# SwiGLU values of the experts transposed on VectorE in 32x32 blocks, and the down-projection cut to match

**Profile.** The page is one execution under the profiler, slowest core; times in us unless marked ns, Lnnn a source line. Parts: engine busy times, 40 slices in busy tenths (PEclk is TensorE's granted clock), DMA queues, the critical chain, the costliest instruction groups (busy, mean ns, idle before and its releaser), DMA issues.

```text
span 1090.5 us, 22341 instructions
## 1 busy us (share of the span) xinstructions
PE 1044.9 (96%) x9946; PEld 671.3 (62%) x9946; DVE 296.1 (27%) x509; ACT 264.0 (24%) x451; POOL 39.9 (4%) x50
## 2 busy tenths in 40 slices
PE   8999999999999999999999999999879999999884
PEld 6887888888788855564344567763224468865221
DVE  5777555554577651100000100100000100010101
ACT  6645544443564331001001001001001000100002
POOL 1200000000002000001000010001000001001000
PEclk9999999999999989999999999999999999999898
DMA  9964556555424459999999999999999999999993
GB/s 348 385 217 154 192 173 259 186 193 193 155 109 177 160 214 384 335 357 397 427 426 427 425 346 426 427 325 427 427 429 426 428 332 425 427 369 379 429 424 137
DMA packets 72468, 351.07 MB, mean 322 GB/s; under 512 B 5438, under 2 KB 30238, under 8 KB 46992
## 3 DMA queue, kind: packets, MB, share of 16 engines
q1 hardware_dynamic: 69872, 341.16, 80.5%
q0 software_dynamic: 2096, 7.82, 1.9%
q10 hardware_dynamic: 400, 0.63, 0.2%
HBM read 346.27 MB, written 6.03 MB: 323 GB/s over the span
## 4 chain that ended last, share of the span: by engine, by line
PE 82%; DMA 12%; DVE 3%; issue 1%; ACT 1%; DVEq 0%; ACTq 0%; SPq 0%
PE psum L1456 79%; DMA ring<-in_exp_w_up 6%; PE psum L1453 3%; DMA ring<-in_exp_w_gate 3%; DMA ring<-in_exp_w_down 3%; DVE w_lo L545 1%; DMA bucket_sb<-const_buckets 1%; DVE prob L1159 1%; DVE xg_lo L1337 0%; DVE aT_lo L1049 0%; DVE x_sb L1062 0%; DVE psums L1151 0%; DVE proj L1192 0%; DVE proj L1109 0%; ACT L894 0%
## 5 line engine op out<-in xcount | busy, mean ns | idle before, releaser
L1456 PE MATMUL psum<-ring,tok_b 128*32 128x320 f32 (+1 forms) x2304 | 174.8, 465 | 2.3 <-DVE tok_b L1299 2.3
L1456 PE MATMUL psum<-w_hi,aT_hi 128*128 128x512 f32 (+1 forms) x400 | 155.0, 390 | 3.1 <-DVE aT_lo L1049 2.9
L545 DVE TENSOR_TENSOR w_lo<-raw,w_hi 128x1024 fp32r<-128x1024 f32 x118 | 145.2, 1238 | 44.8 <-PE psum L1456 43.8
L1456 PEld LDWEIGHTS psum<-ring,tok_b 128*32 128x32 f32 x2304 | 122.4, 111 | 52.7 <-issue 20.9
L1456 PE MATMUL psum<-w_hi,aT_lo 128*128 128x512 f32 (+1 forms) x400 | 152.3, 384 | 0.0
L1456 PE MATMUL psum<-ring,heH 128*32 128x256 f32 x2640 | 147.5, 382 | 1.3 <-issue 1.3
L536 ACT ACTIVATE w_hi<-raw 128x1024 fp32r<-128x1024 f32 x118 | 124.0, 1059 | 87.6 <-PE psum L1456 86.3
L1456 PE MATMUL psum<-ring,tok_s 128*64 128x512 f32 (+1 forms) x576 | 122.5, 578 | 14.2 <-DMA ring<-in_exp_w_up 12.0
L1456 PEld LDWEIGHTS psum<-ring,heH 128*32 128x32 f32 x2640 | 87.5, 111 | 57.8 <-issue 4.6
L1419 DVE SCALAR_TENSOR_TENSOR hidH<-psum,info_e,hidH 128x384 f32<-128x384 f32 (+1 forms) x30 | 17.0, 584 | 368.3 <-PE psum L1456 368.0
L1456 PE MATMUL psum<-ring,tok_a 128*32 128x384 f32 (+1 forms) x1536 | 114.4, 460 | 0.7 <-DMA ring<-in_exp_w_gate 0.6
(11 more groups left out here) (237 smaller groups left out, 646.0 us busy)
## 6 DMA issues: line engine op xcount, KB each, us to landing
ring<-in_exp_w_gate SPq DMA_DIRECT2D x64, 1408.0 KB, 29.6
ring<-in_exp_w_up SPq DMA_DIRECT2D x64, 1408.0 KB, 32.0
ring<-in_exp_w_down SPq DMA_DIRECT2D x44, 1024.0 KB, 30.6
ring<-in_exp_w_down SPq DMA_DIRECT2D x26, 1536.0 KB, 31.8
raw<-in_w_in SPq DMA_DIRECT2D x17, 1024.0 KB, 6.5
raw<-in_ffn_w_gate SPq DMA_DIRECT2D x22, 512.0 KB, 3.7
raw<-in_ffn_w_up SPq DMA_DIRECT2D x22, 512.0 KB, 4.7
raw<-in_ffn_w_down SPq DMA_DIRECT2D x11, 1024.0 KB, 4.8
```

The lines of the kernel that those rows point to most:

```text
L545: eng.tensor_tensor(low_slot(p), raw_piece(front_slot(p // 2), p % 2), high_slot(p).bitcast(F32), ALU.subtract).then_inc(lo_vec, 1)
L1456: return pe.matmul(dst, a, b, start=start, stop=stop, skip_group_check=True)
```

**Timings so far.**

| What | Value |
| --- | --- |
| median of 3 runs | 1090.97 us (1089.01 to 1093.04) |
| profiled execution, span in the trace | 1092.61 us, 1090.5 us |
| TensorE matmul busy | 1044.9 us (96%) |
| VectorE, ScalarE busy | 296.1 us (27%), 264.0 us (24%) |
| moved by DMA | 351.07 MB, mean 322 GB/s |
| granted TensorE clock | 0.986 |

**Reference program.**

```python
def swiglu(h, w_gate, w_up, w_down):
    return (jax.nn.silu(h @ w_gate) * (h @ w_up)) @ w_down

def moe_swiglu(h, router_w, w_gate, w_up, w_down):
    logits = (h @ router_w).astype(f32)
    top_val, top_idx = lax.top_k(logits, TOP_K)
    top_w = jax.nn.softmax(top_val, axis=-1)
    gates = jnp.sum(jax.nn.one_hot(top_idx, N_EXPERTS, dtype=f32) * top_w[..., None], axis=-2)
    y = jnp.zeros_like(h)
    for e in range(N_EXPERTS):
        y = y + gates[..., e:e + 1].astype(h.dtype) * swiglu(h, w_gate[e], w_up[e], w_down[e])
    return y
```

**Change tried.** VectorE's own transpose, which works within 32x32 blocks, takes the place of the identity matmuls and of ScalarE's copies. Strip j of 32 partitions then holds 32 rows of D_FF block j, so a down K-tile takes 32 rows of each of the four blocks, and a down load has four runs of rows; every expert has 8 down units (6 of 3 K-tiles, 2 of 2) in place of 9 or 10. Light experts use the heavy form with 2 groups of 32. The banks rotate from expert to expert, and the last expert's spreading takes 16 matmuls in place of 4.

```diff
-H_PARTS = [(0, 384), (384, 320)]
-H_DOWN = [(0, j, 3) for j in range(4)] + [(1, j, 2) for j in range(4)] + [(2, 0, 2)]
-S_REGIONS = [(0, 512), (512, 512), (1024, 384)]
+GROUPS = [2 if p in SMALL else 3 for p in range(POSITIONS)]
+BLOCK = D_FF // 4
+PARTS = [(0, 384), (384, 320)]
+REGION = [[(g, first, width) for first, width in PARTS for g in range(n)] for n in GROUPS]
+DOWN = [(96 * u, 3) for u in range(6)] + [(576 + 64 * u, 2) for u in range(2)]
+DOWN_KT = [sum(n for _, n in DOWN[:u]) for u in range(len(DOWN))]
+PART_UNITS, TURNS = 4, [[(0, 4)], [(4, 6), (6, 8)]]
...
                     else:
-                        part, j, n = H_DOWN[m - GU_LOADS]
-                        dst = ring[:, slot, 0:n * D_MODEL].rearrange("p (k n) -> p k n", k=n)
-                        if part < 2:
-                            src = rows_of(H_COLS * j + H_PARTS[part][0], n * P, n)
-                            sp.dma_start(dst, src).then_inc(e_landed[slot], 16)
-                        else:
-                            for h in range(2):
-                                src = exp_w_down[0, bass.ds(e, 1)].rearrange("e (a b) n -> e a b n", a=2)
-                                first = H_COLS * h + H_COLS - 64
-                                src = src[:, :, first:first + 64, :].rearrange("e a b n -> b (e a) n")
-                                sp.dma_start(dst[64 * h:64 * h + 64, :, :], src).then_inc(e_landed[slot], 16)
+                        first, n = DOWN[m - GU_LOADS]
+                        blocks = exp_w_down[0, bass.ds(e, 1)].rearrange("e (j r) n -> (e j) r n", j=4)
+                        src = blocks[:, first:first + QUARTER * n, :].rearrange("j (c k) n -> j c (k n)", k=n)
+                        sp.dma_start(ring[:, slot, 0:n * D_MODEL], src).then_inc(e_landed[slot], 16)
...
                     dve.scalar_tensor_tensor(out=hidden(s, n), in0=up_region(s, n), scalar=info_e[:, s % 4, g, 0:1], in1=hidden(s, n),
                                              op0=ALU.mult, op1=ALU.mult).then_inc(e_hid, 1)
+                    dve.wait_ge(e_hid, regions(r, s) + (n + 1))
+                    for u, end in TURNS[PARTS.index((first, width))]:
+                        col, n_k = DOWN[u]
+                        src = hid[:, g, col:col + QUARTER * n_k * (end - u)].rearrange("p (u c k) -> p u k c", c=QUARTER, k=n_k)
+                        kts = slice(DOWN_KT[u], DOWN_KT[u] + n_k * (end - u))
+                        dst = he[s][:, kts, QUARTER * g:QUARTER * (g + 1)].rearrange("p (u k) c -> p u k c", k=n_k)
+                        dve.transpose(dst, src).then_inc(e_turned, 1)
...
+                    for g in range(GROUPS[s]):
+                        if u == 0:
+                            pe.wait_ge(e_turned, turned_he(r, s) + len(TURNS[0]) * (g + 1))
+                        if u == PART_UNITS:
+                            pe.wait_ge(e_turned, turned_he(r, s) + len(TURNS[0]) * GROUPS[s] + len(TURNS[1]) * (g + 1))
+                        for i in range(DOWN[u][1]):
+                            first_one, last_one = u == 0 and i == 0, m == E_UNITS - 1 and i == DOWN[u][1] - 1
                             for c in range(4):
                                 rows = slice(QUARTER * c, QUARTER * (c + 1))
+                                ins = mm(down_out(s, g)[rows, :], he[s][:, DOWN_KT[u] + i, QUARTER * g:QUARTER * (g + 1)],
+                                         ring[:, slot, i * D_MODEL + SEQ * c:i * D_MODEL + SEQ * (c + 1)], first_one and (g != 1 or s in SMALL), last_one)
                     ins.then_inc(unit_used, 1)
...
                 for t in range(TT):
-                    for half in range(2):
-                        rows = slice(SLOTS_S * half, SLOTS_S * (half + 1))
-                        mm(bank(SPREAD_BANKS[2 * t + half]), put[rows, t * P:(t + 1) * P], oe_last[rows, :], True, True).then_inc(spread, 1)
+                    for g in range(2):
+                        for c in range(4):
+                            rows = slice(QUARTER * c, QUARTER * (c + 1))
+                            ins = mm(psum[:, 4 * t + c, 0:SEQ], put[rows, g, t * P:(t + 1) * P], oe_last[rows, g, :], g == 0, g == 1)
+                            if g == 1 and c % 2 == 1:
+                                ins.then_inc(spread, 1)
```

More of the change, by code:

```diff
@@ L69 @@
 LAST = N_EXPERTS - 1
-SLOTS_S, SLOTS_H = P // 2, 96
-QUARTER, GROUPS = P // 4, 3
-CAPACITY = [SLOTS_S if p in SMALL else SLOTS_H for p in range(POSITIONS)]
-MAX_PASSES = 3
-H_COLS = D_FF // 4
-H_PARTS = [(0, 384), (384, 320)]
-H_REGIONS = [(g, first, width) for first, width in H_PARTS for g in range(GROUPS)]
-H_DOWN = [(0, j, 3) for j in range(4)] + [(1, j, 2) for j in range(4)] + [(2, 0, 2)]
-S_COLS = D_FF // 2
-S_REGIONS = [(0, 512), (512, 512), (1024, 384)]
-S_DOWN = [(c, h, first, min(2, w) if w == 4 else w) for c, w in enumerate((4, 4, 3)) for h in range(2)
-          for first in ((0, 2) if w == 4 else (0,))]
+QUARTER = P // 4
+GROUPS = [2 if p in SMALL else 3 for p in range(POSITIONS)]
+MOST_GROUPS = 3
+CAPACITY = [QUARTER * g for g in GROUPS]
+SLOTS_S, SLOTS_H = min(CAPACITY), max(CAPACITY)
+MAX_PASSES = 3
+BLOCK = D_FF // 4
[4 more added lines that the diff above has]
+PART_UNITS, TURNS = 4, [[(0, 4)], [(4, 6), (6, 8)]]
 GU_K = DK
 GU_LOADS = 2 * GU_K
[L85 to L88, removed]
+E_UNITS = GU_LOADS + len(DOWN)
+REGIONS = [len(r) for r in REGION]
+TURNED = [sum(map(len, TURNS)) * g for g in GROUPS]
 def before(counts):
     return [sum(counts[:p]) for p in range(POSITIONS + 1)]
-UNITS_BEFORE, REGIONS_BEFORE, OUTS_BEFORE = before(UNITS), before(REGIONS), before(OUTS)
+REGIONS_BEFORE, TURNED_BEFORE, OUTS_BEFORE = before(REGIONS), before(TURNED), before(GROUPS)
+OFFSET = [0]
+for groups in GROUPS[:-1]:
+    OFFSET.append((OFFSET[-1] + 2 * groups + (0 if groups == 3 else 6)) % 8)
 E_RING = 11
@@ L111 @@
 TOLD_BEFORE = [sum(map(len, GATHERS[:g])) for g in range(N_GATHERS + 1)]
-ROWS_BEFORE = [sum(OUTS[p] for who in GATHERS[:g] for p in who) for g in range(N_GATHERS + 1)]
-ACT_BANKS, VEC_BANKS = (0, 2), (1, 3)
-INFO_BANK = [7, 4, 4, 4]
+ROWS_BEFORE = [sum(GROUPS[p] for who in GATHERS[:g] for p in who) for g in range(N_GATHERS + 1)]
+ACT_SHARE, VEC_SHARE = (0, 2), (1, 3)
+GATHER_BANKS = [(0, 1, 2, 3)] + [tuple((OFFSET[s] + 6 + b) % 8 for b in range(4)) for s in GATHER_IN]
+INFO_BANK = [7] + [(OFFSET[s] + 2) % 8 for s in GATHER_IN]
 SORT_STEPS = 15
 PICK_TURN = 4
+PUT_BANK = (OFFSET[LAST] + 5) % 8
 WARM_COPY, WARM_CHOICE, WARM_MARK = 2, 10, 5
@@ L141 @@
 C_CAP = C_WHO + SORTED
-C_HALF = C_CAP + POSITIONS
-C_QUARTER = C_HALF + 1
+C_QUARTER = C_CAP + POSITIONS
 C_ALL = C_QUARTER + 1
@@ L248, in trunk @@
         info = sb("info", [P, TT, N_EXPERTS, 3])
-        info_e = sb("info_e", [P, 4, GROUPS, 3])
-        row_f = sb("row_f", [P, 4, GROUPS])
-        row_e = sb("row_e", [P, 4, GROUPS], U32)
+        info_e = sb("info_e", [P, 4, MOST_GROUPS, 3])
+        row_f = sb("row_f", [P, 4, MOST_GROUPS])
+        row_e = sb("row_e", [P, 4, MOST_GROUPS], U32)
         table_first = sb("table_first", [P, 1])
@@ L314, in trunk @@
         logits_T = at("logits_T", 16384, [N_EXPERTS, SEQ])
[L316 to L319, removed]
+        he = [at(f"he{g}", 8192, [P, FT, QUARTER * g]) for g in GROUPS]
+        hid = at("hid", 16640, [P, MOST_GROUPS, BLOCK])
         back_a = at("back_a", 25088, [P, 2, D_MODEL])
-        oe_last = at("oe_last", 33280, [P, D_MODEL // 2])
-        oe = at("oe", 35328, [P, GROUPS, SEQ])
-        oe_s = at("oe_s", 35328, [P, D_MODEL // 2])
+        oe_last = at("oe_last", 33280, [P, 2, SEQ])
+        oe = at("oe", 35328, [P, MOST_GROUPS, SEQ])
+        put = at("put", 35328, [P, 2, TT * P])
         xg_lo = at("xg_lo", 38912, [P, TT, D_MODEL], F32R)
@@ L369, in gate_region, with down_out, turned_he @@
         def gate_region(s, n):
-            return psum[:, n, 0:(S_REGIONS if s in SMALL else H_REGIONS)[n][-1]]
+            return psum[:, (OFFSET[s] + n) % 8, 0:REGION[s][n][-1]]
         def up_region(s, n):
[L375 to L380, removed]
+            return psum[:, (OFFSET[s] + (4 if s in SMALL else 6) + n) % 8, 0:REGION[s][n][-1]]
+        def down_out(s, g):
+            b, col = (OFFSET[s] + g, 0) if s in SMALL else (OFFSET[s] + 4 + g // 2, (g % 2) * SEQ)
+            return psum[:, b % 8, col:col + SEQ]
         def hidden(s, n):
[L384 to L388, removed]
+            g, first, width = REGION[s][n]
+            return hid[:, g, first:first + width]
         def regions(r, s):
             return REGIONS_BEFORE[POSITIONS] * r + REGIONS_BEFORE[s]
+        def turned_he(r, s):
+            return TURNED_BEFORE[POSITIONS] * r + TURNED_BEFORE[s]
         def used(r, s):
-            return (UNITS_BEFORE[POSITIONS] - 2 * POSITIONS) * r + (UNITS_BEFORE[s] - 2 * s)
+            return (E_UNITS - 2) * (POSITIONS * r + s)
         def outs(r, s):
@@ L502, in load_slot @@
         def load_slot(s, m):
-            return (UNITS_BEFORE[s] + m) % E_RING
```

(194 more changed lines are left out.)

32 lines of the change are left out of this document (12 added, 20 removed).

**Predicted.** The weight stream was taken to set the pace from 400 us on: 1091 - 24.5 (falls) + 1 (final spreading) = 1067.5 us, a little less for the first expert's share: 1066 us, range 1050 to 1078 us.

**After the run.** The edit cost 69.4% of the run time.

The kernel after takes 1850.67 us (median of 4, 1847.9 to 1891.73) against 1092.01 us before (median of 4); the ratio is 1.694, with a 95% interval of 1.687 to 1.701. The longest of the four times, 1891.73 us, comes from a run in a slower state of the chip and isn't in the ratio. The forecast was 1066 us.

What follows compares the result with a forecast made beforehand.

Steps and rivals of the forecast that it cites:

- the 64-partition loads: Ten loads of the last down unit, two per heavy expert, matched to the stream's falls to 266 to 298 GB/s.
- whole 128-partition loads: Loads that the change puts in place of the ten 64-partition loads of the heavy experts' last down unit.
- 24.5 us for the falls of the stream: From 400 us on, four falls lack 10.5 MB against their neighbours, or 24.5 us at 427 GB/s, taken as saved.
- Its bad case: Strided VectorE transposes of about 2 us expose some 10 us per heavy, 5 per light expert: about 1130 us; slower 0.06.
- the stream sets the end: From 400 us on, weight loads set the pace at 425 to 430 GB/s in most slices; the last load sets the end.
- taking the transposes off TensorE would buy mostly waiting: Transposes, 22.4 us in all, leave TensorE; heavy experts shorten by about 2.9 us each, but that mostly buys waiting.

**Why the prediction was wrong.**

**The main cause.** The kernel was forecast at 1066 us and takes 1850.67 us because every down load now runs on what amounts to four of the sixteen DMA engines. Its source is written as four blocks outermost, then 32 rows of each, and the load is dealt out by that outermost loop. In the down stretches the DMA share is 0.25 to 0.26 and the rate 106 to 108 GB/s, where the kernel before had full engines and 427 GB/s. With each unit loaded from one run of rows instead, 128 partitions outermost, and all else of the change kept, the kernel took 1064.75 us; its down products then meet other rows of the weights than the reference's, so this kernel measures a time and is no replacement. With each unit as two loads of two blocks, it took 2692 us at a share of 0.13 and 54 GB/s. With four loads of one block each, 32 rows outermost, all engines were busy and the kernel took 1270.39 us. So in these runs the count of the outermost loop, 4, 2 or 32, set how many engines worked, up to the sixteen there are; the addresses, runs and bytes were the same in those three. No run kept the result of the reference and reached the full rate.

The Trainium skill, in DMA: Bandwidth & Descriptors (Why a DMA increments its semaphore by 16 and not by 1), says that a copy is dealt over the largest number of engines up to 16 that divides the slowest loop of both sides, and that loads queued by SyncE take the lowest-numbered ones. The runs agree: shares of 0.25 and 0.13 for loops of 4 and 2, and two loads of two blocks that together kept a share of 0.13 and no more.

**The size.** An expert's down weights are 2816 x 1024 x 4 bytes, 11.5 MB. At 427 GB/s they take 27 us, at 108 GB/s 107 us: 80 us more for each of eight experts, 640 us. Against the 1064.75 us with one run of rows per unit, the loss is 786 us, or 98 us per expert. Most of the other 18 us per expert can be seen in the trace, though no run took them apart. Before the stream is back at its full rate, all engines are busy again, but at about 230 GB/s. The kernel after from 580 us on, busy tenths and GB/s in slices of 5 us:

```profile
DMA  9942222222222222222222228999999999999972
GB/s 428 430 193 108 111 105 96 102 108 108 111 108 108 108 108 108 111 106 106 108 108 108 111 107 213 230 233 231 225 267 223 309 378 430 425 425 419 418 327 111
```

The eight slices from 213 to 309 GB/s lack 7.4 MB against 427 GB/s, or 17 us. The loads issued there are the next gate and up loads, of 128 partitions each. In the same kind of stretch at about 520 to 555 us, 8 KB pieces, the size in which the last two down units are moved, take the time of some four engines in the trace, and 11 KB pieces of the gate loads that of the other twelve. Both take nearly twice as long as in the whole trace: 576 ns in the median against 309, and 786 against 422. So a backlog on a quarter of the engines goes with slower loads on all of them; why, no run shows. An issue of a down load also holds SyncE for 14.0 us in the median, against 0.33 us with one run of rows, and the gate loads come behind it in SyncE's order.

**The step that failed.** The prediction said that the change replaces the 64-partition loads "by whole 128-partition loads", and took it that these move at full rate: its sum takes off 24.5 us for the falls of the stream and has no term for the rate of the new loads. That rate was 108 GB/s, and an expert's down weights took 107 us and not 27. The prediction goes by the destination, which is whole, and says nothing of the source's order of loops, though the diff shows it: "j (c k) n -> j c (k n)" with four blocks. Its bad case lay in the wrong place too, at slow VectorE transposes of 2 us and 1130 us in all. The largest transposes took 0.72 us on average, and with one run of rows per load TensorE waited 1.1 us for transposes in all.

**What held.** The prediction put the falls of the stream in the kernel before, to 266 to 298 GB/s once per heavy expert, down to two 64-partition loads, and said that the stream sets the end. With one 128-partition load of as many bytes in their place (of other rows, in one run), and no other change, the kernel before went from 1097.92 to 1067.84 us on the same chip; 24.5 us had been read from the falls, and the interval of the ratio gives 20 to 36 us. That taking the transposes off TensorE would buy mostly waiting agrees with the runs, though none changes the transposes alone. The whole change with one-run loads took 1064.75 us, only 3 us less; all four of its times lie below all four of the other's. TensorE was busy 17 us less there (1018.0 against 1035.3 us) and waited 10 us longer for weights (22.6 against 12.4 us).

**What the low clock isn't.** In the kernel after the mean granted clock from 399 to 1842 us is 0.76, between the levels of 1.2 and 2.4 GHz, and a down matmul takes 552 ns in place of 382. The clock fell where TensorE waited: it is 0.83 from 600 to 640 us and 0.61 from 645 to 725 us, stretches in which down loads set the pace. It is read here as an effect of the loss and not its cause, since TensorE waited 619 us for down weights, and a faster clock would have made it wait longer; no run changed the clock alone. With one run of rows per load the clock is 0.989, the upper level, and the same matmuls take 382 ns.

**What to carry to other kernels.**

When a diff rewrites a load, read both sides as loops, and look at the count of the outermost one before anything else: full partitions and the same bytes say nothing if the source begins with a loop of four. In a profile, look at the DMA share beside a low rate: here 108 GB/s at a share of 0.25 came from loads on a quarter of the engines, and 226 GB/s at a share near 1 from engines that all worked and were slowed; the cures differ. And look for the smallest part of a change that carries its gain: here the two half loads of each heavy expert held nearly all that the whole change could bring.

**What the runs showed of the hardware that had not been expected.**

Splitting a four-block load into four 32-partition loads put all engines to work, but at 216 to 250 GB/s, about half of 427, and the kernel took 1270 us. Around the two 64-partition loads of the kernel before, the stream fell to about the same rate, 174 to 256 GB/s, again with all engines busy. So loads that fill a part of the partitions one after the other, though together they fill all, ran at about half rate here. Whole loads weren't safe from a low rate either: while down loads of the kernel after still took the time of some four engines, its 128-partition gate and up loads ran beside them, and the whole stream moved 213 to 309 GB/s.

The Trainium skill, in SBUF — State Buffer (Door 1: The DMA port swizzle), gives a reason: partitions 0 to 63 lie on one half of the ports, 64 to 127 on the other, and 32 adjacent partitions reach as many ports as 64. The rates of the 32- and the 64-partition loads agree with it; no run took the loads in another order, which would test it, and what slowed the whole loads stays open.
